# Sample queries of paged attention: through DRAM and a broadcast read in place of spreading products

## What was changed

ScalarE no longer makes repeated copies of the queries nor the selecting matrices; TensorE turns the queries straight from `feat`, ScalarE copies the 8 rows to `vts`, and GpSimd's queue stores them to a DRAM buffer of 8 x 1024 elements. After that store has landed, `load_query` reads one row at a time back into all 128 partitions of `q_row`, again on GpSimd's queue. Load b waits until the products with sample b - 2 are done. Loads 0 to 4 are issued ahead of the store of the new keys, loads 5 to 7 behind it. The subtractions, the spreading products and the copies out of PSUM are gone, and VectorE waits for the landing.

```diff
--- before.py
+++ after.py
@@ -72,8 +72,6 @@
 PAGE_SLOTS = 8
 NORM_STEPS = 4
 STRIPE = 32
-LO_ROW = 32
-QROWS = LO_ROW + NSAMP
 SQ_STEPS = 2 * DC + 1
 
 
@@ -284,9 +282,7 @@
         tail_pages = over("tail_pages", "actl", TAIL, [P, 4, D])
         feat_pages = over("feat_pages", "feat", 2 * TAIL, [P, 2, D])
         q_row = over("q_row", "acth", 0, [P, 2, D])
-        sel = over("sel", "tbuf", 0, [QROWS, NSAMP, P], F32R)
-        q_split = over("q_split", "vts", 0, [QROWS, D], F32R)
-        q_copies = over("q_copies", "gbuf", 0, [P, DC, QROWS // NSAMP, NSAMP])
+        q_scratch = nc.dram_tensor("sample_queries", [NSAMP, D], F32)
         prod = over("prod", "actl", 0, [P, 2, D])
         relb = over("relb", "gs", 0, [BUCKETS, NSAMP, MH])
         of_strip = over("of_strip", "gs", 512, [BUCKETS, STRIP + 1])
@@ -364,16 +360,13 @@
         mask_landed = sem("mask_landed")
         q_turned = sem("q_turned")
         q_copied = sem("q_copied")
-        q_lowered = sem("q_lowered")
-        q_repeated = sem("q_repeated")
+        q_stored = sem("q_stored")
         keys_landed = [sem(f"keys_landed{s}") for s in range(PAGE_SLOTS)]
         values_landed = [sem(f"values_landed{s}") for s in range(PAGE_SLOTS + 4)]
         bias_landed = sem("bias_landed")
-        sel_made = sem("sel_made")
         k_stored = sem("k_stored")
         new_z_made = sem("new_z_made")
-        q_spread = sem("q_spread")
-        q_ready = sem("q_ready")
+        q_landed = [sem(f"q_landed{n}") for n in range(2)]
         new_qk_made = sem("new_qk_made")
         rinv_turned = sem("rinv_turned")
         rinv_t_done = sem("rinv_t_done")
@@ -1972,6 +1965,12 @@
                           .rearrange("a p h d -> p (a h d)"))\
                 .then_inc(keys_landed[n % PAGE_SLOTS] if n < NPG else values_landed[value_place(n)], 16)
 
+        def load_query(pool, b):
+
+            need(pool, keys_multiplied, NPAGES * (b - 1))
+            pool.dma_start(q_row[:, b % 2, :], q_scratch.ap()[b:b + 1, :].broadcast_to([P, D]))\
+                .then_inc(q_landed[b % 2], 16)
+
         def by_key(h, n):
 
             last = strip[:, h, n - 1:n]
@@ -1991,10 +1990,17 @@
             shifted = bass.AP(tensor=scratch.ap().tensor, offset=0,
                               ap=[[1, P], [STRIP + 1, MH], [1, 2 * P]])
             pool.dma_start(strip[:, :, :], shifted).then_inc(strip_landed, 16)
+            pool.wait_ge(q_copied, 2)
+            pool.dma_start(q_scratch.ap(), vts[:, 0:D]).then_inc(q_stored, 16)
+            pool.wait_ge(q_stored, 16)
+            for b in range(NSAMP // 2 + 1):
+                load_query(pool, b)
             pool.wait_ge(unturned, 2 * (IN2["turn"] + DC))
             pool.dma_start(A["k_new_prompt"][0, 0].rearrange("(b p) h d -> p b (h d)", p=P),
                            vt[:, :, D:2 * D]).then_inc(k_stored, 16)
             store(pool, A["k_new_sample"][0].rearrange("b o h d -> (b o) (h d)"), vts[:, D:2 * D])
+            for b in range(NSAMP // 2 + 1, NSAMP):
+                load_query(pool, b)
             pool.wait_ge(mm_done, 2 * ph[("out", 2)]["piece"])
             pool.memset(sp_tok[:, :, :, :], 0.0).then_inc(new_z_made, 1)
             pool.tensor_tensor(new_qk[:, :, :], feat[:, 0:DC, SEQ:TOK], feat[:, DC:2 * DC, SEQ:TOK], ALU.mult)\
@@ -2042,7 +2048,6 @@
         KEYS_FROM = DC + 1
         LATE_SPLITS = {3 + n: (IN2["piece"] + 3 * DC // 2 + n // 2, n % 2) for n in range(2 * SLOTS)}
 
-        SPREAD_AT = {DC + 1: 0, **{DC + 2 * b: b for b in range(1, NSAMP - 1)}, 3 * DC - 3: NSAMP - 1}
 
         def keys_at(i):
 
@@ -2124,22 +2129,12 @@
                 if i == 4:
                     pe_rows(pe)
                 if i == DC:
-                    pe.wait_ge(q_repeated, 1)
+                    pe.wait_ge(bank_read, t0 + DC)
                     pe.wait_ge(rinv_t_done, 1)
                     moba_v.wait(pe, "rows")
                     for c in range(DC):
-                        pe.transpose(QB[0:QROWS, c // 4, c % 4 * P:(c % 4 + 1) * P],
-                                     q_copies[:, c, :, :].rearrange("p r b -> p (r b)"), ident[:, :])\
-                            .then_inc(q_turned, 1)
-                if i in SPREAD_AT:
-                    b = SPREAD_AT[i]
-                    pe.wait_ge(q_lowered, 2)
-                    pe.wait_ge(sel_made, 2)
-                    need(pe, q_ready, b)
-                    for e in range(2):
-                        mm = pe.matmul(QB[:, e, :], sel[:, b, :], q_split[:, e * 512:(e + 1) * 512], start=True,
-                                       stop=True, skip_group_check=True)
-                    mm.then_inc(q_spread, 1)
+                        pe.transpose(QB[0:NSAMP, c // 4, c % 4 * P:(c % 4 + 1) * P], feat[:, c, SEQ:TOK],
+                                     ident[:, :]).then_inc(q_turned, 1)
                 if i == 3 * DC - 2:
                     pe.wait_ge(v_read, DC - 2)
                     pe_score(pe, 0)
@@ -2172,12 +2167,6 @@
                     split_lo(dve, 2 * (p + SLOTS) + half + 1, slot, half, KC)
                 if i == 5:
                     vector_rows(dve)
-                if i == DC:
-                    for e in range(2):
-                        dve.wait_ge(q_copied, e + 1)
-                        low = q_split[LO_ROW:QROWS, e * 512:(e + 1) * 512]
-                        dve.tensor_tensor(low, QB[LO_ROW:QROWS, e, :], low.bitcast(F32), ALU.subtract)\
-                            .then_inc(q_lowered, 1)
                 for n in keys_at(i):
                     key_scores(dve, n)
 
@@ -2185,7 +2174,7 @@
 
             b = n // NPAGES
             dve.wait_ge(keys_landed[n % PAGE_SLOTS], 16 * (n // PAGE_SLOTS + 1))
-            dve.wait_ge(q_ready, b + 1)
+            dve.wait_ge(q_landed[b % 2], 16 * (b // 2 + 1))
             dve.tensor_tensor(prod[:, n % 2, :], page_slot(n), q_row[:, b % 2, :], ALU.mult)\
                 .then_inc(keys_multiplied, 1)
             dve.wait_ge(keys_multiplied, n + 1)
@@ -2216,11 +2205,6 @@
             scalar_rms(act, IN2["norm"] - 1)
             for i in range(3 * DC):
                 p, half, slot = p0 + i // 2, i % 2, i // 2 % SLOTS
-                if i == DC:
-                    act.wait_ge(bank_read, t0 + DC)
-                    act.activation(q_copies[:, :, :, :], feat[:, 0:DC, SEQ:TOK].unsqueeze(2)
-                                   .broadcast_to([P, DC, QROWS // NSAMP, NSAMP]), ACT.Copy)\
-                        .then_inc(q_repeated, 1)
                 if i < 3 * DC - 2 * SLOTS:
                     split_hi(act, 16 * (p // 2 + 2), 2 * p + half + 1, slot, half, KC)
                 if i == 3 * DC - 1:
@@ -2231,16 +2215,10 @@
                     act.activation(rinv_t[0:NSAMP, NBLK:NBLK + 1], TURN2[1][0:NSAMP, NBLK:NBLK + 1], ACT.Copy)\
                         .then_inc(rinv_t_done, 1)
                     act.wait_ge(rinv_t_done, 1)
-                if i == 4:
-                    act.activation(sel[:, :, :], ident[0:QROWS, 0:NSAMP].unsqueeze(2)
-                                   .broadcast_to([QROWS, NSAMP, P]), ACT.Copy).then_inc(sel_made, 1)
-                    act.wait_ge(sel_made, 1)
-                    act.activation(sel[LO_ROW:QROWS, :, :], ident[LO_ROW:QROWS, LO_ROW:QROWS].unsqueeze(2)
-                                   .broadcast_to([NSAMP, NSAMP, P]), ACT.Copy).then_inc(sel_made, 1)
                 if i == DC:
                     for e in range(2):
                         act.wait_ge(q_turned, 4 * e + 4)
-                        act.activation(q_split[:, e * 4 * P:(e + 1) * 4 * P], QB[0:QROWS, e, :], ACT.Copy)\
+                        act.activation(vts[:, e * 4 * P:(e + 1) * 4 * P], QB[0:NSAMP, e, :], ACT.Copy)\
                             .then_inc(q_copied, 1)
                 if i >= 2 * DC:
                     if i >= 2 * DC + BANKS:
@@ -2248,12 +2226,6 @@
                     act.wait_ge(mm_done, 2 * p0 + i + 1)
                     act.activation(gbuf[:, i % BANKS, :], ps[i % BANKS][:, 0:TOK], ACT.Copy)\
                         .then_inc(v_read, 1)
-                if i in SPREAD_AT:
-                    b = SPREAD_AT[i]
-                    act.wait_ge(q_spread, b + 1)
-                    need(act, keys_multiplied, NPAGES * (b - 1))
-                    act.activation(q_row[:, b % 2, :], QB.rearrange("p e d -> p (e d)"), ACT.Copy)\
-                        .then_inc(q_ready, 1)
                 if i > DC:
                     finish_turn(i - 1)
             finish_turn(3 * DC - 1)
```

## The computation

```
D_MODEL = 1024; SEQ = 256; DEC_BATCH = 8; PAST_LEN = 256; PAGE_SIZE = 128
MOBA_HEADS = 16; MOBA_DH = 64

def moba_qkv(h, w_in):
    q, k, v = jnp.split(h @ w_in, 3, axis=-1)
    ...
qs, kn, vn = moba_qkv(hs, w_in_c[j])
os_ = moba_attention(qs, gather_paged(cache_k[j], page_table, kn, pad),
                     gather_paged(cache_v[j], page_table, vn, pad), pos_s, rel_bias)
...
logits = jnp.einsum('bqhd,bhqtsd->bhqts', qc, ksel, preferred_element_type=jnp.float32) * scale + bias
```

## Where the time went without the edit

| what | value |
|---|---|
| time, median of 3 runs | 1567.63 us (1567.42 to 1567.67) |
| profiled execution, its time and span | 1568.07 us, span 1566.0 us |
| busy over the span: TensorE, VectorE, ScalarE, GpSimd | 97%, 67%, 51%, 7% |
| granted TensorE clock, mean | 0.995 |
| spreading products (L2140) | 16, median 443 ns, 813.5 to 858.4 us |
| copies of turned queries (L2243) | 2, from 810.8 us, 1.05 us together |
| subtractions (L2179) | 2, from 812.2 us, 1.28 us together |
| copies to `q_row` (L2255) | 8, median 1014 ns, 814.6 to 858.8 us |
| pages times query (L2189) | 16, 1.22 us each, 815.9 to 869.6 us |

### One profiled run, no edit

One profiled execution on the slowest core, in us unless ns is written; L12 is line 12 of the kernel. 1 busy time (PEld: TensorE's weight loads), 2 busy tenths in 40 slices (PEclk: granted clock), 3 DMA queues, 4 the chain that ended last, 5 costly groups with the idle time before them and its releaser, 6 DMA issues.

```text
span 1566.0 us, 32796 instructions
## 1 busy us (share of the span) xinstructions
PE 1525.0 (97%) x12742; PEld 1486.5 (95%) x12742; DVE 1047.9 (67%) x1631; ACT 805.0 (51%) x1297; POOL 106.8 (7%) x135
## 2 busy tenths in 40 slices
PE   7999999999999999999999899999999999999998
PEld 5999999999998899999999589999999999999998
DVE  4577856676567567775569767665567786576654
ACT  4566545444345456564455655444465754454442
POOL 1000011000120010000210010000200001200000
PEclk9999999999999999999999999999999999999999
DMA  5454455555555448986599635555554445555553
GB/s 193 148 170 145 153 175 186 187 174 170 190 179 181 151 143 270 293 277 207 185 329 315 225 108 179 173 185 175 175 192 163 140 156 188 167 184 187 186 169 102
DMA packets 268087, 292.69 MB, mean 187 GB/s; under 512 B 6068, under 2 KB 260404, under 8 KB 267982
## 3 DMA queue, kind: packets, MB, share of 16 engines
q1 hardware_dynamic: 264860, 283.32, 55.1%
q0 software_dynamic: 2544, 7.83, 1.4%
q10 hardware_dynamic: 578, 0.08, 0.0%
HBM read 282.99 MB, written 8.22 MB: 186 GB/s over the span
## 4 chain that ended last, share of the span: by engine, by line
PE 89%; DVE 4%; ACT 3%; DMA 2%; issue 1%; SPq 0%; DVEq 0%; ACTq 0%
PE banks L504 27%; PE banks L506 27%; PE banks L508 27%; ACT whi L470 2%; PE banks L971 1%; DVE wlo L478 1%; PE banks L962 1%; PE banks L525 1%; DMA states<-in_state_gla 0%; DMA raw<-in_w_in_b 0%; DVE logit L2069 0%; DMA raw<-in_w_in_a 0%; PE banks L2318 0%; DVE logit L2376 0%; PE banks L2291 0%
## 5 line engine op out<-in xcount | busy, mean ns | idle before, releaser
L470 ACT ACTIVATE whi<-raw 128x1024 fp32r<-128x1024 f32 (+1 forms) x480 | 500.6, 1044 | 609.8 <-PE banks L508 513.3
L478 DVE TENSOR_TENSOR wlo<-raw,whi 128x1024 fp32r<-128x1024 f32 (+1 forms) x480 | 581.1, 1212 | 341.5 <-ACT whi L470 340.9
L504 PE MATMUL banks<-xh,whi 128*128 128x264 f32 x2560 | 740.4, 289 | 2.1 <-DVE xl L626 1.3
L506 PE MATMUL banks<-xl,whi 128*128 128x264 f32 x2560 | 726.5, 284 | 0.0
L508 PE MATMUL banks<-xh,wlo 128*128 128x264 f32 x2560 | 725.8, 284 | 0.0
L504 PEld LDWEIGHTS banks<-xh,whi 128*128 128x128 f32 x2560 | 483.5, 189 | 5.8 <-DVE xl L626 2.0
L506 PEld LDWEIGHTS banks<-xl,whi 128*128 128x128 f32 x2560 | 483.9, 189 | 0.7 <-issue 0.5
L508 PEld LDWEIGHTS banks<-xh,wlo 128*128 128x128 f32 x2560 | 481.1, 188 | 0.0
L504 PE MATMUL banks<-acth,whi 128*128 128x264 f32 x1216 | 346.2, 285 | 1.7 <-DVE actl L1721 1.5
L506 PE MATMUL banks<-actl,whi 128*128 128x264 f32 x1216 | 345.5, 284 | 0.0
L508 PE MATMUL banks<-acth,wlo 128*128 128x264 f32 x1216 | 345.0, 284 | 0.0
(11 more groups left out here) (322 smaller groups left out, 1036.1 us busy)
## 6 DMA issues: line engine op xcount, KB each, us to landing
raw<-in_w_up SPq DMA_DIRECT2D x88, 1024.0 KB, 5.0
raw<-in_w_in_a SPq DMA_DIRECT2D x48, 1024.0 KB, 5.0
raw<-in_w_down SPq DMA_DIRECT2D x32, 1024.0 KB, 5.1
raw<-in_w_out_a SPq DMA_DIRECT2D x24, 1024.0 KB, 5.1
raw<-in_w_down SPq DMA_DIRECT2D x16, 768.0 KB, 4.3
raw<-in_w_in_b SPq DMA_DIRECT2D x12, 1024.0 KB, 5.2
raw<-in_w_in_c SPq DMA_DIRECT2D x12, 1024.0 KB, 6.8
states<-in_state_gla SPq DMA_DIRECT2D x8, 512.0 KB, 7.3
```

The lines of the kernel that those rows point to most:

```text
L470: act.activation(whi[:, slot, 0:k, side], raw[:, slot, 0:k, side], ACT.Copy)\
L478: dve.tensor_tensor(wlo[:, slot, 0:k, side], raw[:, slot, 0:k, side], whi[:, slot, 0:k, side].bitcast(F32), ALU.subtract)\
L504: pe.matmul(bank[:, 0:TOK], whi[:, slot, c, side], rh[:, c0 + c, :], start=(c0 + c == 0), stop=False)
L506: pe.matmul(bank[:, 0:TOK], whi[:, slot, c, side], rl[:, c0 + c, :], start=False, stop=False)
```

## Timing with the edit

Slower: a run takes 0.75% more time than it did.

| | before | after |
|---|---|---|
| time, median of the runs compared | 1567.53 us (4 runs, 1565.38 to 1567.67) | 1579.28 us (4 runs, 1576.82 to 1580.55) |
| ratio to the kernel before, 95% interval | | 1.0075 (1.0063 to 1.0088) |
| profiled execution, its time and span | 1568.07 us, span 1566.0 us | 1578.33 us, span 1576.4 us |

The account below looks back on a forecast made before the run. VectorE's 54 us chain of key pages, starting when the first query row arrives, was taken to set the end: 1567.6 + 14 (first row) + 2 (later rows) - 1 (saved work) = 1582.6 us; predicted 1582.5, range 1573 to 1592.

Parts of the forecast that it names:

- the first query row: Ahead of VectorE's first key page: store and broadcast read bring the row at 829.5 to 830 us, not 815.85; 14 us later.
- later rows: Rows after the first, with 6 to 7 us between buffer freeing and use at the end: 2 us added for 4 MB more traffic.
- saved work: Fewer spreading products and subtractions in layer 2's attention: at most 1 us given back.
- The store behind the strip: 32 KB query store queued behind the strip load on GpSimd's queue, issued at 810.0 us: taken to land at 821 us.
- a store that does not queue: Case without the queueing behind the strip (4.5 us and 7 us): time near 1576 us; no chance of its own given.
- the first broadcast read: 512 KB read of the first query row after the store: 8.5 us, as a like read in the kernel before.
- TensorE's 5.3 us: Eight pairs of spreading products, 0.66 us each, taken off TensorE: about 5.3 us, lost while it waits for the first row.

## Looking back

### Why the prediction of a slower kernel was right, and which terms were off

The forecast was 1582.5 us (1573 to 1592), slower with a chance of 0.93; the time was 1579.28 us, against 1567.53 before. The forecast added 14 us for the first query row, 2 us for later rows, and took off 1 us for saved work. I judge these terms by the stage of layer 2's attention in the trace, from the reciprocal of the norm ahead of it to that of the next norm. It grew by 13.1 us, from 155.9 to 169.0: 10.1 us ahead of the first page, 4.5 us between the ninth page and the tenth, and 1.5 us less in all the rest. So the first term was 3.9 us too large and the second 2.5 us too small. The two errors partly cancel, and that the sum came so close is to that extent luck.

- **The main cause.** The first query row now needs a store to DRAM and a read back, one after the other, before VectorE can multiply its first key page. VectorE works in order, so the weight splits behind that product wait too (none between 812.27 and 826.27 us), and TensorE runs dry: it was busy 1.55 of the 10 us from 816 us on. VectorE's idle time ahead of the first page was 10.03 us. With the first two rows read early from another tensor, and the store and the other reads left in place, the kernel took 1569.93 us, ratio 1.0013 (1.0001 to 1.0026) in place of 1.0075: 9.4 of the 11.8 us. The early reads had a cost of their own in that kernel (its first page came 1.5 us later in the stage than before the change), so 9.4 us is, if anything, too little.
- **The store behind the strip.** I took the 32 KB store to land at 821 us, about 9 us after the copies, held by a 2 MB load (the strip of biases) ahead of it on GpSimd's queue. It took 8.6 us and landed with that load, 35.0 us into the stage where my figure amounts to 35.2. This term was right. With the 2 MB load moved behind the first two reads the store took 2.1 us, the wait fell to 3.78 us and the kernel took 1573.56 us; my estimate for a store that does not queue was 1576. That run takes away the load's traffic together with its place in the queue; for the place speak the landings, 818.15 and 818.3 us here and about 0.2 us apart or less in five more traces. The Trainium skill, page "DMA: Bandwidth & Descriptors", section "Queues, rings and completion order", says that on each DMA engine descriptors are consumed in ring order, in a paragraph on the queues of SyncE and ScalarE, and adds that a later transfer can still be complete before an earlier one. The landings here, on GpSimd's queue, agree with the order. The same page, section "Anatomy of one DMA — SWDGE (gpsimd) path", puts about 2 us of fixed cost on a transfer, mostly until the write is confirmed. The 2.1 us of the store with nothing ahead of it agrees; the reads of 8 KB from the same queue, in three traces of kernels with such tiny reads, took 4.3 to 4.7 us in the median and do not.
- **The read was mis-sized.** I gave 8.5 us to the first broadcast read, the median of a like read of the same 512 KB elsewhere in the kernel. The chain shows 4.83 us for it, 3.7 us less. That is why the first page came 10.1 us later counted from the start of the stage (7.7 us by the clock of the span, as the stage began 2.4 us sooner), and not 14.
- **The later loss was of another kind.** I added 2 us for later rows that would come too late for their page. In the profiled execution VectorE waited for a query row only once, at the start; in a second trace of the same kernel it waited for a later one as well, for 0.30 us. What came late was a piece of weights, issued at 846.82 us and landed 12.73 us later, while a 1 MB store of the new keys (847.74 us) and the read of a query row (851.74 us) shared the DMA engines; VectorE stood idle for 4.44 us. The reads are what made it late: in four traces with full reads the piece took 10.9 to 12.7 us to land and the step from the ninth page to the tenth 6.3 to 8.1 us, in three with reads of 16 elements, with the store of the keys as before, 8.0 to 9.1 us and 3.5 to 4.4 us. In the times it is less clear: side by side on one chip 1576.64 against 1574.34 us with overlapping intervals, and with the first rows read early 1569.93 against 1568.07 us, but in an earlier comparison, not side by side, no difference (1579.28 against 1579.54 us).
- **The saved work bought little, and how little is open.** I expected TensorE's 5.3 us to be lost in the wait and 1 us at most to come back. VectorE sets the pace from page to page: it was 98% busy from 816 to 866 us before the change, and from its first page to its ninth it took 30.6 us before and 30.2 us after, with the spreading products gone. Over all sixteen pages, late piece aside, the gain was 1.2 us. With the first rows read early and the others tiny the time was 1568.07 us, ratio 1.0007 (0.9991 to 1.0023). That does not show the saving to be nothing, because that kernel had a cost of its own: the early reads held up a weight piece (12.3 us to land in place of 8.3), and the first page came 3.4 us later in the stage than before the change. Against that the part behind the last page was 3.0 us shorter, for a reason not found.
- **What stays open.** Why the stages ahead of the change scatter by up to 5 us between executions (the attention stage began at 783.35 to 788.65 us with the same code ahead of it) was not looked into. The stage itself scatters as well: two traces of the kernel after have 169.0 and 164.9 us. Of these 4.1 us, 1.0 lie ahead of the first page, 1.8 at the late weight piece and 1.6 behind the last page, less 0.4 between.

### What to carry to other kernels

When data goes through DRAM to be spread over partitions, price the two landings in series and look at which engine waits first: here an in-order engine that was already full behind that point, so 10 us of wait cost about 9.4 us of time, though TensorE, VectorE and ScalarE all had less to do. Look at what is queued ahead of a small urgent transfer; a 2 MB load that nobody needed for another 50 us stood in front of it and made up 6 of the 10 us. Extra traffic in a stretch where the DMA share was already at 0.9 showed here mainly as a late piece of something else (10.9 to 12.7 us to land in place of 8 to 9), hardly as a wait for the extra copies themselves (0.4 us at most behind the first). An experiment that moves a transfer out of the way puts it beside others: look in its trace for what it made late there, before its time is read as a price.

### What the runs showed that I had not expected

- A read of one 4 KB row into 128 partitions (512 KB) landed in 4.83 us right after the store, where a like read in another stage took 8.5 us in the median (6.4 to 11.3). Over its eight uses in the kernel after it took 4.3 to 8.8 us, a factor of two for the same transfer. That it depends on what else is in flight is likely, but was not tested.
- TensorE's granted clock fell when it ran dry: 0.72 on average in the ten microseconds in which it was busy 1.55, 0.77 in the next ten in which it was busy 9.60, and 1.00 in the rows from 836 to 856 us. In single microseconds it stood at 0.50, the 1.2 GHz level, from 821 to 830 us, though TensorE had work again from 826.4 us on, and at 1.00, the 2.4 GHz level, from 831 us. The late weight piece brought it down again, to 0.66 on average from 856 to 866 us. TensorE's busy time in the stage fell by only 2.5 us though products worth 5.3 us were gone, and these slow stretches can account for the rest. An estimate from the rows: at 0.77 a matmul took 148 ns (9.60 us for 65), at 1.00 it took 121 ns (9.19 us for 76), and at 0.66 180 ns (5.04 us for 28), so the two slow stretches cost about 1.7 us each.
- Moving the strip made it later itself (13.3 us to land against 11.1), but it landed at 832 us and was first used at 874.0 us in that trace, and nothing there waited for it.
